# Second mixer of a two-block network: another order for gates, scans, pooling and output product

## The chip, the cores and the metric

The kernel runs on one core of a Trainium2 chip. The metric is the time on the device of one execution, in microseconds (us). The kernel before took 761.02 us, the median of three runs (760.86 to 761.23).

## The reference, cut to what matters

The program computes two transformer blocks over 256 tokens of 1024 channels, in float32. The change lies in the mixer of the second block, an mLSTM in two directions beside a multi-scale pooling, and in the product behind it:

```
proj = einsum('bsd,dp->bsp', h, w_in)
q, k, v, o, gates, u = split(proj)                       # 512, 512, 512, 512, 16, 512 columns
log_i = gates[:, 0] + b_igate
log_f = log_sigmoid(gates[:, 1] + b_fgate)
hm = mlstm_scan(q, k, v, log_i, log_f) forwards + backwards     # 4 heads of 128
hm = hm * rsqrt(mean(hm * hm, per head) + EPS) * g_head
y_a = sigmoid(o) * hm
mixed = window means of u (4 groups, windows 2, 4, 8, 16) - u
y_b = einsum('bsgc,gce->bsge', mixed, w_pool) * pool_scale
y = concatenate([y_a, y_b]) @ w_out
```

## The kernel before, in words

The five engines run five programs that are written out one after the other in `build` (`tensor_program`, `scalar_program`, `vector_program`, `gpsimd_program`, `sync_program`). Nothing schedules them: each engine does its instructions in the order in which its program names them, and semaphores (`wait_ge`, `then_inc`) hold it back. So an instruction that waits holds all that stands behind it on its engine.

**Products.** Tokens lie in two tiles of 128 (`t` = 0, 1). A weight matrix comes as slabs of 4 x 128 rows (1 MB each, five buffers, loaded by SyncE), and each slab is worked as two units of 2 x 128 rows. ScalarE rounds a unit to its high part (`highs`, L1116), VectorE subtracts that to get the low part (`lows`, L1735), and TensorE multiplies three times for each row block (high by high, high by low, low by high: L478, L479, L480). There are four unit buffers, so unit i waits for the products of unit i - 4. A matrix of 1024 rows and 512 columns has four units; for each group of units (`groups`, four units) TensorE does all units of tile 0 and then all of tile 1, so eight steps of six matmuls. ScalarE and VectorE split the next matrix's units during the second half of the steps, that of tile 1.

**Interleaving.** `products`, and on the other engines `walk`, are generators. `advance(chunk, n)` lets them do n steps, and what stands between two calls is worked in between. This is the order that the change edits.

**The second mixer** does its matrices in the order `q2`, `gu0` (16 gate columns and half of the pooling input u), `k2`, `v2`, `gu1` (the other half of u), `o2`, and then the output product `w_out2_0` and `w_out2_1`. Around them:

- *Gates.* VectorE copies the gate columns out of the bank (`empty_gu0`, L2235), adds the bias for both tiles (L2257), and lays the input gates out (L2262). ScalarE takes the absolute value (L1510), exp (L1512) and log (L1515), with two loads of function tables. VectorE finishes log-sigmoid (L2268), TensorE turns the gates to rows (L889, "gate_rows"), ScalarE copies them out (L1521), VectorE runs four scans along the tokens (L2276 to L2283), and TensorE turns the results back to columns (L966, "gate_cols").
- *Heads.* For each of the eight pairs of head and direction (`n`) TensorE makes the `decay` (bank 4 or 5, the two "tr" banks), ScalarE its exp, VectorE weighs the scores (`weigh`), TensorE makes `numerators` (bank 6 or 7, the two "aux" banks), VectorE divides (`head_out`), and ScalarE squares each head once both directions are in (`square_heads`).
- *Pooling.* For each of four groups `pooling_window` (L949) and `pooling_map` (L958) on the aux banks, which they share with the numerators; ScalarE copies between the two (`empty_window`), VectorE scales the result (`pool_scaled`, L2354).
- *Output.* GpSimd multiplies the heads by `g_head` (`gained_head`) and takes the power -1/2 of the mean squares (`power`), ScalarE takes sigmoid of o, VectorE multiplies (`gated`, L2370), TensorE turns (`turn_gated`, L530), ScalarE and VectorE split the result in high and low (L1127, L1756). The pooled half is split by `pooled_high` and `low_pooled` (L2361). `w_out2_0` starts with the rows of the pooled half (`starts=(4, 0)`).
- *Modulation rows.* `ada_row` (L2043) on VectorE adds up a second weight stream in between; TensorE sums it over the partitions (`ada_sum`).

Of the kernel before, what the change touches and what calls it, by code (L numbers as in the profile page):

```python
# [9 lines left out]
ALU = mybir.AluOpType  # L10
AX = mybir.AxisListType

P = 128
# [42 lines left out]
class WeightPlan:  # L56


    def __init__(self, raw):
        self.raw = raw  # L60
        self.slabs, self.units, self.chunks = [], [], {}
# [7 lines left out]
    def split(self, name, w, c0, n, starts=None, before=None):  # L69
# [13 lines left out]
        self.chunks[name] = units  # L83
# [8 lines left out]
    def groups(self, name):  # L92
        units = self.chunks[name]
        rest = len(units) % SPLIT_UNITS
        return ([units[:rest]] if rest else []) + [units[i:i + SPLIT_UNITS]
                                                   for i in range(rest, len(units), SPLIT_UNITS)]


def build(nc, io, out):
# [40 lines left out]
    with ExitStack() as ctx:  # L140
# [208 lines left out]
        for i in range(2):  # L349
            W.split(f"w_out2_{i}", io["w_out_2"][0], i * BANK, BANK, starts=(4, 0))  # L350
# [81 lines left out]
        def tensor_program():  # L432
# [451 lines left out]
            advance(chunk, 5)  # L884
# [6 lines left out]
            advance(chunk, 1)  # L891
# [49 lines left out]
            def pooling_window(g):  # L941
                key = ("window", g)
                bank = fill_next(key, "aux")
# [4 lines left out]
                for s in range(NT):  # L948
                    last = te.matmul(bank.ap[:, 0:T], u_pool[:, s, tile(g)], window[:, s, g, :],  # L949
                                     start=s == 0, stop=s == NT - 1)  # L950
                filled(key, last)

            def pooling_map(g):
                key = ("pool_map", g)
                bank = fill_next(key, "aux")
                taken(("window", g))
                pe.wait_ge(w_pool_landed, 16)
                filled(key, te.matmul(bank.ap[:, 0:T], wp[:, g, :], mixT[:, g % 2, :], start=True, stop=True))  # L958

            chunk = products("v2", uT_h, uT_l, mix2_inputs, pairs[1])  # L960
            advance(chunk, 1)
# [7 lines left out]
            advance(chunk, 1)  # L969
# [24 lines left out]
            pooling_window(0)  # L994
# [3 lines left out]
            pooling_window(1)  # L998
            advance(chunk, 1)
            pooling_map(0)  # L1000
            pooling_window(2)
            advance(chunk, 1)
            numerators(6)
            pooling_map(1)
            pooling_window(3)
            advance(chunk, 1)
            pooling_map(2)
            advance(chunk, 1)
            numerators(7)
            pooling_map(3)  # L1010
            advance(chunk, 1)
# [14 lines left out]
            advance(chunk, 1)  # L1026
# [79 lines left out]
        def scalar_program():  # L1106
# [397 lines left out]
            empty_qk("q2", 1)  # L1504
            finish(chunk)
# [1260 lines left out]
```

## Time and profile before

| | |
|---|---|
| median of 3 runs | 761.02 us (760.86 to 761.23) |
| profiled execution | 759.83 us |
| its span, first to last instruction | 758.5 us |
| mean granted TensorE clock | 0.991 of 2.4 GHz |
| TensorE busy | 711.2 us (94%) |
| VectorE, ScalarE, GpSimd busy | 521.5, 367.6 and 60.8 us |
| HBM | 195 GB/s over the span |

The profile comes from one execution, whose span lies 1.3 us under its own time. Times of rows are us from the span's start. TensorE's matmuls are pipelined: the distance from one start to the next is what a matmul costs, and the duration beside it is longer.

### The profile page before, as it was taken

How to read it: one execution, taken by the hardware profiler on the slowest of the kernel's cores; microseconds unless marked ns; L12 is line 12 of the kernel's file. 1: busy time of each engine (PE TensorE's matmuls, PEld its weight loads, DVE VectorE, ACT ScalarE, POOL GpSimd, SP SyncE). 2: the span in 40 equal slices, each digit the busy share in tenths (PEclk: the TensorE clock that was granted, in tenths of full speed). 3: DMA queues.
4: the chain of work that ended last, by engine and by line, in shares of the span. 5: the costliest groups of instructions: out<-in, count | busy, mean ns of one | idle time of the engine just before them, and what ended most of it. 6: DMA issues, size and time to landing. Idle time of an engine off the chain costs nothing.

```text
span 758.5 us, 9227 instructions
## 1 busy us (share of the span) xinstructions
PE 711.2 (94%) x3543; PEld 582.6 (77%) x3543; DVE 521.5 (69%) x798; ACT 367.6 (48%) x609; POOL 60.8 (8%) x100
## 2 busy tenths in 40 slices
PE   4899999999999999999999979899798999999996
PEld 3787886777777878888888858697677888887885
DVE  5664666655688777877677586765688677775745
ACT  4553555556445544353545435554454555533531
POOL 2452000300001100000000030001100000000000
PEclk9999999999999999999999989999999999999999
DMA  9858632332337687784867757464336555538451
GB/s 320 299 186 282 212 116 93 112 111 77 108 118 275 237 315 275 261 313 156 277 219 261 273 140 277 137 227 166 111 115 207 178 171 200 184 126 304 156 191 56
DMA packets 78716, 148.72 MB, mean 196 GB/s; under 512 B 3284, under 2 KB 13824, under 8 KB 78544
## 3 DMA queue, kind: packets, MB, share of 16 engines
q1 hardware_dynamic: 76464, 142.85, 54.3%
q0 software_dynamic: 1776, 4.58, 2.1%
q10 hardware_dynamic: 432, 0.70, 0.3%
q8 instruction: 28, 0.46, 0.3%
q14 instruction: 16, 0.13, 0.1%
HBM read 147.07 MB, written 1.05 MB: 195 GB/s over the span
## 4 chain that ended last, share of the span: by engine, by line
PE 72%; DVE 14%; ACT 5%; issue 3%; DMA 3%; POOL 2%; SPq 0%; DVEq 0%; ACTq 0%; POOLq 0%
PE bank L478 17%; PE bank L480 17%; PE bank L479 17%; PE bank L506 7%; DVE weights_low L1735 6%; PE bank L508 4%; ACT weights_high L1116 3%; PE bank L530 3%; PE bank L692 1%; DMA raw_weights<-in_w_in 1%; PE bank L727 1%; DMA raw_weights<-in_w_ff 1%; PE bank L797 1%; DVE ada_acc L2043 1%; DVE uT L1756 1%
## 5 line engine op out<-in xcount | busy, mean ns | idle before, releaser
L1735 DVE TENSOR_TENSOR weights_low<-raw_weights,weights_high 128x1024 fp32r<-128x1024 f32 (+4 forms) x222 | 257.6, 1177 | 141.7 <-ACT weights_high L1116 140.1
L1116 ACT ACTIVATE weights_high<-raw_weights 128x1024 fp32r<-128x1024 f32 (+4 forms) x222 | 224.2, 1021 | 165.7 <-PE bank L480 118.1
L478 PE MATMUL bank<-weights_high,uT 128*128 128x512 f32 (+4 forms) x560 | 223.3, 399 | 12.2 <-DVE weights_low L1735 6.1
L480 PE MATMUL bank<-weights_low,uT 128*128 128x512 f32 (+4 forms) x560 | 212.8, 380 | 0.0
L479 PE MATMUL bank<-weights_high,uT 128*128 128x512 f32 (+4 forms) x560 | 212.4, 379 | 0.0
L478 PEld LDWEIGHTS bank<-weights_high,uT 128*128 128x128 f32 x560 | 107.2, 191 | 35.4 <-DVE weights_low L1735 10.2
L480 PEld LDWEIGHTS bank<-weights_low,uT 128*128 128x128 f32 x560 | 106.8, 191 | 19.5
L479 PEld LDWEIGHTS bank<-weights_high,uT 128*128 128x128 f32 x560 | 107.1, 191 | 17.1 <-issue 1.7
L478 PE MATMUL bank<-weights_high,hidden_high 128*128 128x512 f32 x216 | 86.0, 398 | 0.4 <-DVE weights_low L1735 0.4
L480 PE MATMUL bank<-weights_low,hidden_high 128*128 128x512 f32 x216 | 84.1, 390 | 0.0
L479 PE MATMUL bank<-weights_high,hidden_low 128*128 128x512 f32 x216 | 84.1, 389 | 0.0
L506 PE MATMUL bank<-uT,weights_high 128*128 128x512 f32 x224 | 79.4, 399 | 0.0
L2043 DVE SCALAR_TENSOR_TENSOR ada_acc<-raw_weights,c_act,ada_acc 128x512 f32<-128x512 f32 x96 | 71.8, 748 | 1.9
L508 PE MATMUL bank<-uT,weights_low 128*128 128x256 f32 x224 | 62.9, 281 | 0.0
L506 PEld LDWEIGHTS bank<-uT,weights_high 128*128 128x128 f32 x224 | 42.1, 188 | 10.4
L478 PEld LDWEIGHTS bank<-weights_high,hidden_high 128*128 128x128 f32 x216 | 40.5, 188 | 9.8 <-issue 1.5
L479 PEld LDWEIGHTS bank<-weights_high,hidden_low 128*128 128x128 f32 x216 | 40.6, 188 | 9.1 <-issue 1.0
L480 PEld LDWEIGHTS bank<-weights_low,hidden_high 128*128 128x128 f32 x216 | 40.5, 188 | 8.6
L508 PEld LDWEIGHTS bank<-uT,weights_low 128*128 128x128 f32 x224 | 42.3, 189 | 0.0
L2556 POOL TENSOR_TENSOR stat<-stat,minus_half 128x1 f32<-128x1 f32 (+2 forms) x11 | 9.3, 844 | 368.0 <-DVE stat L1762 324.6
L530 PE MATMUL bank<-constants,xn 128*128 128x128 f32 x132 | 22.4, 297 | 16.1 <-DVE xn L1770 8.8
L1315 ACT ACTIVATE rows_c_d<-bank,score_negmax 128x128 f32<-128x128 f32 (+1 forms) x48 | 19.7, 416 | 35.0 <-DVE score_negmax L1944 33.1
(265 smaller groups left out, 635.0 us busy)
## 6 DMA issues: line engine op xcount, KB each, us to landing
raw_weights<-in_w_ff SPq DMA_DIRECT2D x32, 1024.0 KB, 5.3
raw_weights<-in_w_in SPq DMA_DIRECT2D x24, 1024.0 KB, 6.4
raw_weights<-in_w_ada SPq DMA_DIRECT2D x24, 1024.0 KB, 7.3
raw_weights<-in_w_gate SPq DMA_DIRECT2D x10, 1024.0 KB, 5.4
raw_weights<-in_w_up SPq DMA_DIRECT2D x10, 1024.0 KB, 5.7
raw_weights<-in_w_down SPq DMA_DIRECT2D x10, 1024.0 KB, 5.4
raw_weights<-in_w_out SPq DMA_DIRECT2D x8, 1024.0 KB, 5.0
raw_weights<-in_w_in SPq DMA_DIRECT2D x4, 528.0 KB, 5.8
```

Source lines behind the costliest of these rows:

```text
L478: te.matmul(dst, xh, wh, start=u["opens"] and j == 0, stop=False)
L479: te.matmul(dst, xl, wh, start=False, stop=False)
L480: last = te.matmul(dst, xh, wl, start=False, stop=u["closes"] and j == u["kn"] - 1)
L506: te.matmul(quad[m].ap[:, :], high[:, w_at, cols], in_hl[:, k, :, :], start=u["opens"] and j == 0, stop=ends, skip_group_check=True)
L508: last = te.matmul(quad[m].ap[:, 0:T], low[:, w_at, cols], in_hl[:, k, 0, :], start=False, stop=ends, skip_group_check=True)
L530: last = te.transpose(bank.ap[0:s.shape[1], i * P:i * P + s.shape[0]], s, ident[0:s.shape[0], 0:s.shape[0]])
L692: te.matmul(s, nqT[rows, h % HPG, tile(q)], kswT[rows, :, 0:width], start=True, stop=False, skip_group_check=True)
L1116: sc.activation(high[:, at, 0:u["kn"] * u["n"]].rearrange("p (k n) -> p k n", k=u["kn"]), W.view(u["slab"])[:, u["at"]:u["at"] + u["kn"], ...
L1315: last = sc.activation(e[:, c, :], s[:, c, :], ACT.Exp, bias=nmax[:, n % 4, c:c + 1], accum_out=sums4[:, n % 4, c:c + 1])
L1735: v.tensor_tensor(l, W.view(u["slab"])[:, u["at"]:u["at"] + u["kn"], :], h.bitcast(F32), ALU.subtract).then_inc(unit_low, 1)
L2043: v.scalar_tensor_tensor(sums, W.view(slab)[:, k % 4, :], c_act[:, k:k + 1], sums, ALU.mult, ALU.add).then_inc(ada_rows, 1)
L2556: gp_.tensor_tensor(cols, cols, minus_half[:, 0:n], ALU.pow).then_inc(inverse_rms, 1)
```

## The change

It edits only the second mixer and the first half of its output product.

- **Gates.** The bias is added for each tile as the gate columns leave the bank; VectorE makes minus the absolute value in one instruction, before it copies the rest of `gu0`. ScalarE loads exp's table with a dummy exp ahead of the split of `k2`'s units, and has no Abs. TensorE turns the gates after four steps of `k2` in place of five, and the scans' results after two steps of `v2` in place of one.
- **Scans.** VectorE does two `ada_row`s less ahead of the log-sigmoid, one unit split in place of three between the two pairs of scans, and `ada_scale(8)` and `new_x(0)` later, in `v2`.
- **Pooling.** Two groups share a bank: `pooling_windows` and `pooling_maps` twice each in place of four and four, on the tr banks, later in `o2`. ScalarE empties `gu1` ahead of the squares.
- **Output gate.** tanh(o/2) in place of sigmoid(o); the head's gain is multiplied by (1 + tanh) on VectorE (`gains`), GpSimd's `gained_head` goes; the factor 1/2 lies in the mean squares (times 4 before the power -1/2), which are worked in two parts, three heads and then the fourth.
- **Output product.** `w_out2_0` goes by groups of two units: two steps of tile 0, two of tile 1, and so on.

```diff
+        units, by = self.chunks[name], self.by[name]
+        rest = len(units) % by
+        return ([units[:rest]] if rest else []) + [units[i:i + by] for i in range(rest, len(units), by)]
...
-            W.split(f"w_out2_{i}", io["w_out_2"][0], i * BANK, BANK, starts=(4, 0))
+            W.split(f"w_out2_{i}", io["w_out_2"][0], i * BANK, BANK, starts=(4, 0), by=(2, SPLIT_UNITS)[i])
...
-            def pooling_window(g):
-                key = ("window", g)
-                bank = fill_next(key, "aux")
+            def pooling_windows(b):
+                key = ("windows", b)
+                bank = fill_next(key, "tr")
...
-            advance(chunk, 1)
+            advance(chunk, 2)
             turn_gated(0)
             advance(chunk, 2)
             turn_gated(1)
...
             chunk = walk("gu0", highs)
             advance(chunk, 2)
             empty_qk("q2", 1)
+            act.wait_ge(ones_set, 1)
+            sc.activation(dn[:, 0, 0:1], ones[:, 0:1], ACT.Exp)
             finish(chunk)
...
-            sc.activation(gates_abs, zf, ACT.Abs).then_inc(scalar_own, 1)
-            act.wait_ge(scalar_own, n_own[0] + 1)
-            sc.activation(gates_log, gates_abs, ACT.Exp, scale=-1.0).then_inc(scalar_own, 1)
+            sc.activation(gates_log, gates_abs, ACT.Exp).then_inc(scalar_own, 1)
...
-                sc.activation(so[:, t, :], f.ap[:, :], ACT.Sigmoid).then_inc(f.emptied, 1)
+                sc.activation(so[:, t, :], f.ap[:, :], ACT.Tanh, scale=0.5).then_inc(f.emptied, 1)
...
+            own(gates_of_mixer2(1))
+            v.scalar_tensor_tensor(gates_abs, zf, -1.0, zf, ALU.mult, ALU.min).then_inc(gates_biased, 1)
             empty_gu0(1)
...
+            def gains(t):
+                taken(("o2", t))
+                dve.wait_ge(head_gain_landed, 16)
+                v.scalar_tensor_tensor(so[:, t, :], so[:, t, :], 1.0, gh[:, :], ALU.add, ALU.mult).then_inc(gained2, 1)
+
+            def mean_squares(part, heads):
+                dve.wait_ge(head_squares, NT * heads.stop)
+                both = ms2.rearrange("p (t h) -> p t h", t=NT)[:, :, heads]
+                v.tensor_scalar(both, both, NORM_EPS, 4.0, ALU.add, ALU.mult).then_inc(variances, 1)
+                n_variances[0] += 1
...
-            for h in range(H2):
-                if h == 2:
-                    ada_open(10)
-                gained_head(h)
-            power(ms2, NT * H2)
+            ada_open(10)
+            for heads in (slice(0, H2 - 1), slice(H2 - 1, H2)):
+                power(ms2.rearrange("p (t h) -> p t h", t=NT)[:, :, heads],
+                      minus_half[:, 0:NT * (heads.stop - heads.start)].rearrange("p (t h) -> p t h", t=NT))
```

On VectorE, from the end of `gu0` through `k2`, the order before is this (L2235, L2236 empty `gu0`, L2043 is `ada_row`, L2257 the bias, L2268 the log-sigmoid, L2276 to L2278 the first scans):

```order
L2235 COPY gate_values<-bank 128x16
L2236 COPY pool_input<-bank 128x248
L2043 SCALAR_TENSOR_TENSOR ada_acc<-raw_weights,c_act,ada_acc 128x512 x2
L2257 TENSOR_TENSOR gate_values<-gate_values,gate_bias 128x32
L2262 COPY gate_padded<-gate_values 128x2x4 x2
L2043 SCALAR_TENSOR_TENSOR ada_acc<-raw_weights,c_act,ada_acc 128x512 x2
L2268 SCALAR_TENSOR_TENSOR gate_padded<-gate_values,gate_scratch 128x2x4 x2
L1735 TENSOR_TENSOR weights_low<-raw_weights,weights_high 128x1024
L2276 SCALAR_TENSOR_TENSOR gate_scans<-ones,gate_rows 32x256
```

and with the change this (L2233 is the bias, L2252 minus the absolute value, L2265 the log-sigmoid, L2275 the first scan):

```order
L2233 TENSOR_TENSOR gate_values<-bank,gate_bias 128x16
L2252 SCALAR_TENSOR_TENSOR gate_scratch<-gate_values 128x2x8
L2238 COPY pool_input<-bank 128x248
L2258 COPY gate_padded<-gate_values 128x2x4 x2
L2041 SCALAR_TENSOR_TENSOR ada_acc<-raw_weights,c_act,ada_acc 128x512 x2
L2265 SCALAR_TENSOR_TENSOR gate_padded<-gate_values,gate_scratch 128x2x4 x2
L2041 SCALAR_TENSOR_TENSOR ada_acc<-raw_weights,c_act,ada_acc 128x512 x2
L2275 SCALAR_TENSOR_TENSOR gate_scans<-ones,gate_rows 32x256
```

The bias and the absolute value have moved ahead of the copy and of the first two `ada_row`s, two more stand behind the log-sigmoid, and no split of a unit stands ahead of the scans.

On VectorE, from the fourth head's second direction to the start of `w_out2_0`, the order before (L2316 is that `head_out`, L2354 `pool_scaled`, L2361 `low_pooled`, L2370 `gated`):

```order
L2316 SCALAR_TENSOR_TENSOR heads_out<-bank,denominators,heads_out 128x128 x2
L2354 TENSOR_SCALAR pool_outT<-bank,vector_columns 128x256
L1735 TENSOR_TENSOR weights_low<-raw_weights,weights_high 128x1024
L2397 TENSOR_SCALAR stat<-stat 128x8
L2361 TENSOR_TENSOR uT<-pool_outT,uT 128x4x128
L2053 SCALAR_TENSOR_TENSOR late_rows<-bank,late_rows 128x512
L1735 TENSOR_TENSOR weights_low<-raw_weights,weights_high 128x1024
L2370 SCALAR_TENSOR_TENSOR heads_out<-heads_out,stat,sigmoid_o 128x128 x4
```

and with the change (L2313 is that `head_out`, L2374 `mean_squares`, L2368 `gains`, L2382 `gated`):

```order
L2313 SCALAR_TENSOR_TENSOR heads_out<-bank,denominators,heads_out 128x128 x2
L1733 TENSOR_TENSOR weights_low<-raw_weights,weights_high 128x1024
L2374 TENSOR_SCALAR stat<-stat 128x2x3
L2368 SCALAR_TENSOR_TENSOR sigmoid_o<-sigmoid_o,head_gain_row 128x512
L2361 TENSOR_TENSOR uT<-pool_outT,uT 128x4x128
L2374 TENSOR_SCALAR stat<-stat 128x2
L1733 TENSOR_TENSOR weights_low<-raw_weights,weights_high 128x1024 x2
L2382 SCALAR_TENSOR_TENSOR heads_out<-heads_out,stat,sigmoid_o 128x128 x4
```

The last pool scaling has gone ahead of `head_out`, the gain has come in ahead of `low_pooled`, and two splits of units now stand ahead of `gated` in place of one.

## Rows read from the trace of the kernel before

**Rows 1.** The page, part 4: the chain of waits, share by engine.
```profile
PE 72%; DVE 14%; ACT 5%; issue 3%; DMA 3%; POOL 2%; SPq 0%; DVEq 0%; ACTq 0%; POOLq 0%
```

**Rows 2.** Waits of TensorE, 460 to 553: line, releaser, us, times, longest.
```profile
PE bank L889 <- DVE gate_padded L2268: 1.9, 1, 1.9
PE bank L937 <- DVE pool_outT L2354: 1.8, 1, 1.8
PE bank L966 <- DVE gate_scans L2283: 1.4, 1, 1.4
PE bank L478 <- DVE uT L2361: 1.2, 1, 1.2
PE bank L530 <- DVE heads_out L2370: 1.1, 1, 1.1
PE bank L949 <- ACT pool_input L1574: 0.8, 1, 0.8
PE bank L949 <- DVE heads_out L2312: 0.7, 1, 0.7
PE bank L478 <- DVE weights_low L1735: 0.3, 1, 0.3
```

**Rows 3.** Timeline of TensorE in `k2` and `v2`: start, duration, line, idle before.
```profile
473.25 0.39 PE L480 MATMUL bank<-weights_low,uT 128*128 128x512 f32 x1
475.58 0.60 PE L889 MATMUL bank<-constants,gate_padded 128*64 128x128 f32 x4 [1.94 <-DVE gate_padded L2268]
...
482.63 0.39 PE L480 MATMUL bank<-weights_low,uT 128*128 128x512 f32 x1
484.46 0.55 PE L966 MATMUL bank<-constants,gate_scans 64*128 64x64 f32 x6 [1.44 <-DVE gate_scans L2283]
```

**Rows 4.** Timeline of VectorE, gates and scans.
```profile
469.82 0.17 DVE L2235 COPY gate_values<-bank 128x16 f32<-128x16 f32 x1
...
470.22 1.53 DVE L2043 SCALAR_TENSOR_TENSOR ada_acc<-raw_weights,c_act,ada_acc 128x512 f32<-128x512 f32 x2
...
479.62 2.36 DVE L1735 TENSOR_TENSOR weights_low<-raw_weights,weights_high 128x1024 fp32r<-128x1024 f32 x2
```

**Rows 5.** Timeline of ScalarE around the gates' tables.
```profile
461.92 0.60 ACT L1486 ACTIVATE q2T<-bank 128x512 f32<-128x512 f32 x1 [0.77 <-PE bank L530]
464.18 3.91 ACT L1116 ACTIVATE weights_high<-raw_weights 128x1024 fp32r<-128x1024 f32 x4 [1.66 <-PE bank L480]
...
473.65 1.28 ACT L1515 ACT_TABLE_LOAD   x1
474.94 0.21 ACT L1515 ACTIVATE gate_scratch<-gate_scratch 128x16 f32<-128x16 f32 x1
```

**Rows 6.** Timeline of TensorE in `o2`, the unit behind the first pooling product.
```profile
516.31 0.58 PE L478 MATMUL bank<-weights_high,uT 128*128 128x512 f32 x1
516.73 0.39 PE L479 MATMUL bank<-weights_high,uT 128*128 128x512 f32 x1
516.96 0.39 PE L480 MATMUL bank<-weights_low,uT 128*128 128x512 f32 x1
```

**Rows 7.** Timeline of VectorE in the output product and behind it.
```profile
540.07 1.13 DVE L2370 SCALAR_TENSOR_TENSOR heads_out<-heads_out,stat,sigmoid_o 128x128 f32<-128x128 f32 x4
541.12 0.68 DVE L2361 TENSOR_TENSOR uT<-pool_outT,uT 128x512 fp32r<-128x512 f32 x1
...
561.08 0.75 DVE L2423 SCALAR_TENSOR_TENSOR xn<-x,stat,late_rows 128x512 f32<-128x512 f32 x1 [0.67 <-POOL stat L2556]
```

**Rows 8.** Timeline of GpSimd, the power -1/2 of two and of eight columns.
```profile
447.22 0.72 POOL L2556 TENSOR_TENSOR stat<-stat,minus_half 128x2 f32<-128x2 f32 x1 [5.13 <-DVE stat L2170]
...
537.91 2.05 POOL L2556 TENSOR_TENSOR stat<-stat,minus_half 128x8 f32<-128x8 f32 x1 [1.56 <-DVE stat L2397]
```

**Rows 9.** Timeline of TensorE at the start of `q2`.
```profile
441.26 0.77 PE L478 MATMUL bank<-weights_high,uT 128*128 128x512 f32 x1 [1.17 <-DVE uT L1756]
441.82 0.63 PE L479 MATMUL bank<-weights_high,uT 128*128 128x512 f32 x1
```

More of the change, by code:

```diff
@@ L67, in slab, with split @@
         return i
-    def split(self, name, w, c0, n, starts=None, before=None):
+    def split(self, name, w, c0, n, starts=None, before=None, by=SPLIT_UNITS):
         rows = w.shape[0] // P
@@ L2254, in vector_program @@
             advance(chunk, 1)
-            taken(("gu0", 1))
-            dve.wait_ge(gate_bias_landed, 32)
-            v.tensor_tensor(gt[:, :, :, :, :], gt[:, :, :, :, :], gb[:, :, :, :].unsqueeze(1).to_broadcast([P, NT, 2, 2, H2]),
-                            ALU.add).then_inc(gates_biased, 1)
-            dve.wait_ge(gates_biased, 1)
-            dve.wait_ge(set2, 1)
-            for d in range(2):
-                v.tensor_copy(gp[:, :, 0, 32 * d:32 * d + H2], gt[:, :, d, 0, :])
-            ada_row(8, 6)
-            advance(chunk, 1)
-            ada_row(8, 7)
             dve.wait_ge(gate_logs, 1)
@@ L2321, in vector_program @@
             advance(chunk, 1)
+            ada_scale(8, row_f, ffn2_gain_landed)
+            ada_row(9, 0)
+            advance(chunk, 1)
             full("gate_cols")
@@ L2381, in vector_program @@
             head_out(5)
+            ada_row(9, 5)
+            advance(chunk, 1)
+            weigh(7)
             ada_row(9, 6)
+            pools_scaled(0)
+            head_out(6)
             advance(chunk, 1)
-            pool_scaled(0)
             ada_row(9, 7)
             advance(chunk, 1)
-            weigh(7)
-            head_out(6)
-            pool_scaled(1)
+            pools_scaled(1)
+            head_out(7)
             advance(chunk, 1)
-            pool_scaled(2)
-            advance(chunk, 1)
-            head_out(7)
-            pool_scaled(3)
-            advance(chunk, 1)
-            dve.wait_ge(head_squares, NT * H2)
-            v.tensor_scalar(ms2, ms2, NORM_EPS, None, ALU.add).then_inc(variances, 1)
-            n_variances[0] += 1
+            mean_squares(0, slice(0, H2 - 1))
+            gains(0)
             low_pooled(0)
-            ada_scale(9, row_f, ffn2_gain_landed)
+            mean_squares(1, slice(H2 - 1, H2))
             finish(chunk)
             gated(0)
+            low_pooled(1)
             def gated_added(name, h, t, ada, n_added):
```

181 lines of the change are left out of this document (86 added, 95 removed).

## The prediction

> **What bounds the kernel now.** I read the chain of waits first: TensorE carries 72% of what ended last [rows 1], so time is won by filling its gaps, and VectorE and ScalarE matter where it waits for them. Then its waits in the stretch that the change edits, from `gu0` to the end of the first output product [rows 2]. Each of them occurs once. The reader is to see that seven of the eight wait for something in the mixer's side work (gates, scans, pooling, head gating) and only the smallest, 0.3 us, for weights; the list names no DMA. The seven sum to 8.9 us of idle time. The timelines then show for each what the releaser stood behind.
>
> A wait costs somewhat more than its idle time, since a matmul counts as busy after the next could have started. In the two that rows 3 show, the last matmul before starts at 473.25 and 482.63, the next could start 0.23 us later (the distance in [rows 6], 516.73 to 516.96), and it starts at 475.58 and 484.46: 2.10 and 1.60 us lost for 1.94 and 1.44 idle. So I add 0.16 us to each wait.
>
> A unit of six matmuls at 0.23 us is one step of 1.37 us.
>
> **Gates: 2.1 us lost before, 0.4 left.** Before, VectorE does two `ada_row`s, 1.53 us, between emptying the gates and adding the bias, and ScalarE loads two tables of 1.28 us behind that [rows 4, 5]. With the change the bias is added where the copy stands, at 469.8, and one table is already there. From 469.8: bias, absolute value, exp, each about 0.2 us, one load of 1.28, log 0.2, log-sigmoid 0.2, and some 0.2 of hand-overs, end near 472.4 [rows 4, 5]. TensorE asks a step earlier than before, so at 473.5 - 1.4 = 472.1. It waits 0.4 us. The two `ada_row`s that still stand ahead of the log-sigmoid run from 470.6 to 472.1, beside the load, and so cost nothing; without that cover they would cost 1.5. Gain 1.7 us.
>
> The dummy exp loads its table on ScalarE between 462.5 and 464.0. There ScalarE is idle for 1.66 us before the split of `k2`'s units [rows 5], and load and exp need 1.28 + 0.21. So I count nothing. If the cover were gone, the splits and with them the 0.3 us wait that opens `k2` [rows 2] would grow.
>
> **Scans: 1.6 us lost before, nothing left.** Before, 8.9 us pass from turning the gates to turning the scans back [rows 3]. The change takes one unit split out of the middle (1.2 us, half of the row with two, [rows 4]) and an `ada_scale` of 0.7 (like the 0.68 of [rows 7]), and a split from ahead of the first scan, of which 0.7 lay on the way. The results are then ready some 6.3 us after 472.5, near 478.8. TensorE asks for them after two steps of `v2`; `v2` starts at 482.6 + 0.2 - 1.4 - 1.7 = 479.7, so it asks at 482.4. The spare time is 3.6 us. Gain 1.6 us. The splits that moved behind the scans must not be late: the second unit of `v2` is split at 479.8 and used at 481.0.
>
> **Pooling: 3.8 us lost before.** Its three waits are 0.8, 0.7 and 1.8 us idle [rows 2], with 0.16 each 3.8. All come from windows, maps and numerators taking turns on two banks, and from ScalarE squaring heads ahead of emptying `gu1`. On the decays' banks, the windows need exp of decays 6 and 7, which ScalarE ends well before, and the numerators have their banks to themselves. Also, a unit behind a pooling product starts 0.42 us late instead of 0.23 (516.31 to 516.73, [rows 6]); six units stand behind one before, three now: 0.6 us. The matmuls are the same. ScalarE's copies and VectorE's scalings halve in number and double in width; they lie beside other work.
>
> One new wait: `ada_sum(9)` needs the bank of the last numerators. Their `head_out` now stands behind a unit split and a pool scaling. From the first step of tile 1: ScalarE's split 1.0 [rows 5], VectorE's 1.2, scaling 0.7, `head_out` 1.1, sum 4.0 and 0.3 of hand-overs; TensorE needs 0.45 + 0.7 for the last maps and numerators and 2.8 for two steps, 3.9. That is 0.4 us. Gain 3.8 + 0.6 - 0.4 = 4.0 us.
>
> **Output product: 2.6 us lost before, 1.3 left.** The waits are 1.2 and 1.1 idle [rows 2], for the pooled half and for the gated heads. Before, the heads' way goes over GpSimd: gain of the fourth head, then eight powers in one instruction of 2.05 us [rows 8]. The change puts the gain on VectorE in two instructions of 0.75 (the 128x512 row of this form, [rows 7]), off the heads' last chain, and has six of the powers done early; the last two cost 0.72, and six lie between 0.72 and 2.05, by columns about 1.6 [rows 8]. Both end before VectorE comes to `gated`. What is late next: the pooled half of tile 0 stands behind a split, `mean_squares` and a `gains`, which leaves about 0.3 us of wait. `gated(0)` stands behind the last two splits. From the end of `o2` that is ScalarE 1.0, VectorE 1.2, `gated` 1.13 [rows 7] and 0.3 of hand-overs, 3.6; TensorE has two steps and the 0.3, so 3.0 and a wait of 0.6 to 0.7. Pairs of units then ask for the pooled half of tile 1 at once (`low_pooled(1)` follows `gated(0)`, 0.2), and for the second tile's heads just in time (0.1). Sum 1.3. Gain 1.3 us.
>
> tanh has no row. Between the widest other functions of ScalarE on 512 columns, 0.60 [rows 5], and the same with a table load of 1.28 before it, I take 0.6, since in the instruction order no load stands there. Sigmoid's load goes; it lay off TensorE's way, so I count nothing for it.
>
> **Sum.** 1.7 + 1.6 + 4.0 + 1.3 = 8.6 us. Behind `w_out2_0` nothing changes, and all of it is released by what came before, so it moves up as a whole. The profiled execution took 759.83 us: 751.2. The median of the runs shown stands 1.2 above that execution, so I forecast 752.4.
>
> *Bounds.* If all the new waits (0.4, 0.4, 1.3) stay away, the gain is 10.7, time 750.3. If VectorE comes one unit split (1.2 us) later at three of these places, `ada_sum(9)`, the pooled half and the heads, the gain is 5.0, time 756.0.
>
> **A rule against the change.** The load's row is 1.28 us and the next function starts 0.01 later (473.65 + 1.28 to 474.94, [rows 5]). The Trainium skill (ScalarE: Activation LUTs, What ACT_TABLE_LOAD costs) adds a drain of about 1.38 us to the load's 1.28, so 2.66 for every switch; by it the dummy exp would not fit into ScalarE's idle 1.66 and the sum would be about 1.2 us smaller. The row shows no such time.
>
> **Rivals.**
>
> *The waits move to VectorE.* Its work in `o2` and the output product is now in one chain (scaling, `head_out`, split, gain, pooled half, two splits, `gated`), where GpSimd took part before. For it: three of the four new waits end there. Against: VectorE had idle time in this stretch. Time 756.0, the upper bound above. Chance 0.20.
>
> *The dummy load is not hidden.* If ScalarE stood still as long again as the load behind it, `k2`'s splits would come 1.28 + 1.28 + 0.21 - 1.66 = 1.1 us later, and all of it would show at the opening of `k2`: 753.5. This is where the skill's drain would show. Against: the row above. Chance 0.04.
>
> *The gain is given back.* If weights were just in time, TensorE would wait for them instead, and the kernel would stay at 761. For it: all loads go through five buffers, each freed by VectorE. Against: no wait of this stretch names a DMA [rows 2], and buffers are freed earlier too. Chance 0.04.
>
> *Slower, by TensorE's clock.* At the start of `q2`, behind a wait of 1.2 us, a matmul's row is 0.63 us long [rows 9] in place of 0.39 [rows 6]: the clock was granted at 1.2 instead of 2.4 GHz. The new waits stand close together at the start of the output product. If they brought that about, each matmul would cost 0.24 us more; 42 of them eat the 8.6 us and 0.2% more. With both output products, 96 matmuls, at half clock: 752.4 + 23.0 = 775.4. Against: behind the first pooling product, which waited 0.8 us [rows 2], the rows are 0.39 long again [rows 6], and the waits that go were longer than those that come. Chance 0.04.
>
> **Chances.** Forecast 0.68, and with the first two rivals 0.92 for faster by over 0.2% (1.5 us, about what a measurement of this kernel can tell from no change). No change 0.04, slower 0.04. The range goes from just under the lower bound, 749.8, to just over the first rival, 756.2; about 0.2 lies outside, most of it between the first rival and no change.
>
> **What would show it.** TensorE's wait at the gates falls to about 0.4 us, that at the scans and all at the pooling products vanish, one of about 0.4 appears at `ada_sum`, and three or four of 0.1 to 0.7 at the output product. The gates are turned near 472.5, `w_out2_1` starts 8 to 9 us earlier, and what follows has the same length. ScalarE's splits of `k2` start at 464.2 still. A gates' wait over 1 us, splits of `k2` at 465, or waits over 1.5 us for `uT` in the output product would prove a step wrong; a second stretch of half clock, or waits for weights in `v2` to `o2`, would prove the forecast wrong.

## The result, and the profile after

| | before | after |
|---|---|---|
| median of four runs each, same chip | 760.94 us (759.42 to 761.23) | 749.08 us (747.81 to 749.51) |
| profiled execution, its span | 759.83 us, 758.5 | 749.51 us, 748.2 |
| mean granted TensorE clock there | 0.991 | 0.994 |
| TensorE busy | 711.2 us (94%) | 707.7 us (95%) |

The ratio is 0.985, with a 95% interval of 0.983 to 0.986. The change is faster, as forecast, but by 11.9 us where 8.6 were forecast, and 749.08 lies 0.7 us below the low end of the range.

First the chain of waits after (page, part 4), which answers to [rows 1]:

```profile
PE 76%; DVE 11%; DMA 4%; ACT 4%; issue 3%; POOL 2%; SPq 0%; ACTq 0%; DVEq 0%; POOLq 0%
```

TensorE carries more of the chain, VectorE less. Then TensorE's waits from 460 to 553, the whole list:

```profile
PE bank L530 <- DVE heads_out L2382: 0.4, 1, 0.4
PE bank L478 <- DVE weights_low L1733: 0.3, 1, 0.3
```

Before, the list has the eight lines of [rows 2] and a ninth, which the prediction left out. It is for the split of the first tile's gated heads:

```profile
PE bank L478 <- DVE uT L1756: 0.2, 1, 0.2
```

So 9.1 us of waits for the mixer's side work have become 0.4. TensorE's timeline after, at the places of [rows 3] and at the output product (start, duration, line, tiles, idle before):

```profile
470.46 0.39 PE L480 MATMUL bank<-weights_low,uT 128*128 128x512 f32 x1
470.98 0.60 PE L889 MATMUL bank<-constants,gate_padded 128*64 128x128 f32 x4
...
480.76 0.39 PE L480 MATMUL bank<-weights_low,uT 128*128 128x512 f32 x1
481.08 0.59 PE L972 MATMUL bank<-constants,gate_scans 64*128 64x64 f32 x6
...
526.18 1.13 PE L797 MATMUL bank<-ada_acc,ones 128*128 128x512 f32 x2
...
532.15 0.66 PE L530 MATMUL bank<-constants,heads_out 128*128 128x128 f32 x4 [0.44 <-DVE heads_out L2382]
...
535.66 0.60 PE L530 MATMUL bank<-constants,heads_out 128*128 128x128 f32 x4
```

From the last matmul ahead to the gates' turn 0.52 us now pass, where 0.23 would be none lost and [rows 3] had 2.33. The scans' turn, `ada_sum(9)` (L797) and the second tile's heads (535.66) follow without a wait.

**Where the time came from.** A stage's length is read off the starts of TensorE's matmuls in the timelines; all in us, the first three from the start of `k2`.

| kernel | gates' turn | `gu1` | `o2` | `o2` to `ada_sum(9)` | to `w_out2_0` | to `w_out2_1` | `k2` to `w_out2_1` |
|---|---|---|---|---|---|---|---|
| before | 9.03 | 31.00 | 44.35 | 24.09 | 3.58 | 13.64 | 85.66 |
| after | 5.87 | 27.69 | 41.04 | 20.03 | 2.53 | 12.97 | 76.57 |

9.09 us were won in these stages, and in both traces the clock is granted at 2.4 GHz throughout them. Behind them the stage up to the next turn is as long as before (10.89 us from `w_out2_1` in both). Profile to profile the difference is 10.3. The other 1.2 us are none of the change's: `k2` starts at 466.55 before and at 465.11 after, 1.4 us earlier, and the rest behind `w_out2_1` is 0.2 us longer after. In the eighteen traces here, the start of `k2` lies between 464.6 and 467.3 and follows no kernel (the changed one had 465.11, 466.78 and 466.19), so it belongs to the execution.

### The profile page after: what moved, and what is told of

The parts are those of the page before. It is cut to its first block, busy times and chain, and to the rows that moved or that the text cites. A ratio compares the mean times of both kernels' runs of the same rounds, so it can differ in the third digit from the quotient of the medians.

```text
span 748.2 us, 9221 instructions
## 1 busy us (share of the span) xinstructions
PE 707.7 (95%) x3543; PEld 579.9 (78%) x3543; DVE 522.2 (70%) x799; ACT 366.6 (49%) x606; POOL 58.7 (8%) x97
## 4 chain that ended last, share of the span: by engine, by line
PE 76%; DVE 11%; DMA 4%; ACT 4%; issue 3%; POOL 2%; SPq 0%; ACTq 0%; DVEq 0%; POOLq 0%
PE bank L478 18%; PE bank L480 17%; PE bank L479 17%; PE bank L506 7%; DVE weights_low L1733 5%; PE bank L508 4%; PE bank L530 3%; ACT weights_high L1116 3%; PE bank L692 1%; DMA raw_weights<-in_w_in 1%; DMA raw_weights<-in_w_gate 1%; PE bank L727 1%; PE bank L797 1%; DMA raw_weights<-in_w_ff 1%; DVE ada_acc L2041 1%
## 5 line engine op out<-in xcount | busy, mean ns | idle before, releaser
L478 PE MATMUL bank<-weights_high,uT 128*128 128x512 f32 (+4 forms) x560 | 222.0, 396 | 11.9 <-DVE weights_low L1733 7.2
L2566 POOL TENSOR_TENSOR stat<-stat,minus_half 128x1 f32<-128x1 f32 (+2 forms) x12 | 10.1, 843 | 393.2 <-DVE stat L1760 324.5
```

Of the source, the lines that this page charges most:

```text
L478: te.matmul(dst, xh, wh, start=u["opens"] and j == 0, stop=False)
L2566: gp_.tensor_tensor(cols, cols, halves, ALU.pow).then_inc(inverse_rms, 1)
```

## The experiments

In this table the kernel before has all 65 of its executions, the changed one all 15. The column on the clock is (1 - mean granted clock) x span, averaged over the executions that come with both (61 and 15; 4 to 7 of each experiment): a stretch of S us at 1.2 in place of 2.4 GHz lowers that mean by S/2 of the span. Over a few executions it is good to about 0.5 us. It is no measure of lost time by itself, since it counts half clock also where TensorE does nothing: in each of the eighteen traces the last 7 us or so, behind TensorE's last matmul, hold 0.8 to 2.2 us of it.

| kernel | median us | ratio to before, 95% | (1 - clock) x span, us |
|---|---|---|---|
| before | 759.6 | | 7.2 |
| after | 749.5 | 0.985, 0.986, 0.988 (three comparisons) | 5.3 |
| gates and scans alone | 756.5 | 0.993 to 0.997 | 5.8 |
| pooling alone | 754.3 | 0.991 to 0.995 | 5.7 |
| output edits undone | 752.0 | 0.989 to 0.992 | 6.2 |
| groups of two undone | 752.4 | 0.988 to 0.992 | 6.0 |
| no early table | 749.2 | 0.983 to 0.987 | 6.0 |
| absolute value back, no early table | 750.0 | 0.983 to 0.988 | 5.1 |
| absolute value back, early table | 748.5 | 0.982 to 0.987 | 5.1 |
| late gates | 750.7 | 0.987 to 0.991 | 5.3 |
| later gates, two runs | 755.5 and 755.1 | 0.993 to 0.996, 0.991 to 0.995 | 8.5 and 8.9 |
| later gates, filled | 752.1 | 0.986 to 0.991 | 6.0 |
| carried on | 748.9 | 0.983 to 0.987 | 5.8 |
| carried on, no early table | 749.6 | 0.984 to 0.988 | 5.1 |

### The two kernels again

> The kernel before once more, unchanged. The two traces so far differ by 1.4 us already where k2's products start (466.55 before, 465.11 after), ahead of everything that the change edits. Theory 1 (executions differ by themselves in the first stretches): the ratio to the kernel before is 1.000 within 0.002, and k2 starts anywhere between 464 and 468 us. Theory 2 (the changed program is faster also outside the stretch that it edits): k2 starts at 466.5 or later in every execution of this program.

> The changed kernel once more, unchanged, on the same chip. Theory 1: the ratio is that of the 9.1 us which the stretch from k2's start to w_out2_1's start lost in the trace, 752/761 = 0.988 (0.986 to 0.990), and k2 starts anywhere between 464 and 468 us. Theory 2: the ratio is 0.985 again (0.983 to 0.986), and k2 starts at 465.2 us or earlier.

> The change again, as the measure for this call: 749.5 us (747.8 to 752.2 as in the runs so far), mean granted clock 0.992 to 0.993.

Before: 759.73 us (757.66 to 762.19, 12 runs). After: 749.49 (747.81 to 752.23, 5 runs) and 750.47 (746.34 to 752.51, 6 runs). Both kernels spread over some 6 us, far more than the three runs of before had shown. Over all executions the gain is 10.1 us between the medians. Theory 1 holds for the start of `k2`: in its second trace the changed kernel has it at 466.78, later than either trace of before (466.55, 466.72). The ratios, 0.986 and 0.988, can't tell the theories apart.

The trace of the repeated kernel before has something that the first had not, behind the gates' wait (timeline of TensorE):

```profile
475.75 0.87 PE L889 MATMUL bank<-constants,gate_padded 128*64 128x128 f32 x4 [1.93 <-DVE gate_padded L2268]
476.28 0.77 PE L478 MATMUL bank<-weights_high,uT 128*128 128x512 f32 x1
476.85 0.63 PE L479 MATMUL bank<-weights_high,uT 128*128 128x512 f32 x1
477.28 0.63 PE L480 MATMUL bank<-weights_low,uT 128*128 128x512 f32 x1
```

The wait is the one of [rows 3], but behind it matmuls take 0.63 us, the length of [rows 9], until 479: the clock is granted at 1.2 GHz. From the gates' turn to `gu1` this trace has 23.40 us, the first one 21.97. So in this execution a wait cost 1.4 us more than its length. This became the second theory.

### One part alone, one part undone

Gates and scans alone: the hunks on `k2`, `v2`, `gates_of_mixer2` and the scans, with everything else as before. Pooling alone: the hunks on windows, maps and their copies, with what moves past them.

> Only the gates' and scans' part of the change, on the kernel before. By my sum TensorE's waits at the turn of the gates (1.9 idle) and at the turn of the scans (1.4) go, all but 0.3: from k2's start to o2's start 41.0 us as with the whole change, in place of 44.35, and from there to w_out2_1's start 41.3 as before: 3.3 us less, ratio 0.9957. Rival (what is won is lost again at the pooling, since that waits for VectorE and ScalarE and not for TensorE): the same 3.3 up to o2, but o2 and the first output product longer by 1 to 3 us, ratio 0.997 to 1.000.

> Only the pooling's part, on the kernel before (sigmoid, GpSimd's gains and groups of four units stay). By my sum the three waits of 0.8, 0.7 and 1.8 go and three restarts: from o2's start to ada_sum(9) 20.0 us in place of 24.1, 4.0 us less; the output product still waits 1.2 and 1.1 or up to 1 us more, since TensorE comes to it 4 us earlier while the heads' way over GpSimd is as long. Total gain 3 to 4 us, ratio 0.995 to 0.996. Rival (the pooling's waits were there only because VectorE was late, and come back at the output product): the output product waits 4 us more, ratio 0.999 to 1.001.

> The change with its third part undone: the output gate is a sigmoid of ScalarE again, the gains of the gate are made by one unit in the old place, and the product with w_out2 goes by four column groups for both row tiles; gates, tables, scans and pooling stay as changed. Theory 1 (each part is worth the TensorE waits of its own stage): from the start of k2 to the second tile's product as in the change up to the rank-one sum (41.0 + 20.0 us), then 2.5 and 14.8 us as in the run with pooling alone, together 78.4 us against 76.5 in the change: 1.9 us over the change, about 751.4 us where the change has 749.5 (ratio 0.988). Rival (the stages lean on each other: an earlier o2 finds VectorE behind, as with the gates alone, where o2 took 1.6 us more): 753.0 us (ratio 0.991).

| kernel | gates' turn | `gu1` | `o2` | `o2` to `ada_sum(9)` | to `w_out2_0` | to `w_out2_1` | sum |
|---|---|---|---|---|---|---|---|
| gates and scans alone | 5.86 | 27.65 | 41.01 | 25.70 | 3.39 | 13.66 | 83.76 |
| pooling alone | 9.04 | 31.02 | 44.37 | 20.03 | 2.49 | 14.81 | 81.70 |
| output edits undone | 5.86 | 27.64 | 41.00 | 20.02 | 2.49 | 14.80 | 78.31 |

Each part brings what it brings in the whole: 3.3 us up to `o2`, 4.1 in `o2`, and the output edits 78.31 - 76.57 = 1.7. The forecast of 78.4 for the last kernel is met in the trace; its median, 752.0, stands 2.5 over the changed kernel's, between the 751.4 of the forecast and the 753.0 of the rival, so it is the trace that decides. Pooling alone leaves one long wait at the output product, TensorE's list from 460 to 553:

```profile
PE bank L530 <- DVE heads_out L2370: 2.2, 1, 2.2
PE bank L889 <- DVE gate_padded L2267: 1.9, 1, 1.9
PE bank L972 <- DVE gate_scans L2282: 1.4, 1, 1.4
```

The 1.1 us had become 2.2: an earlier product meets the old way of the gate. With the gates alone `o2` took 1.6 us more than before. Its waits are the old ones (1.8, 0.8 and 0.7); what is new is the clock. Stretch and length, busy time of PE, PEld, DVE, ACT and POOL, then the granted clock (1.00 is 2.4 GHz), DMA share and GB/s:

```profile
525.00:531.00 6.00, 4.22 (x20) 3.35 (x20) 2.77 (x4) 4.03 (x5) 0.00 (x0) 0.94 0.49 183
531.00:534.20 3.20, 3.20 (x9) 2.43 (x9) 1.48 (x6) 0.70 (x4) 0.72 (x1) 0.58 0.65 195
534.20:540.00 5.80, 3.78 (x14) 2.17 (x12) 4.70 (x10) 3.64 (x5) 2.04 (x1) 1.00 0.19 75
```

Half clock again, behind the pooling's 1.8 us wait. The profiled execution was the one with the lowest mean clock of the seven (0.988, the others 0.991 and 0.994). My rival of "stages that lean on each other" was the wrong reading of the same 1.6 us: where that wait is gone too (output edits undone), `o2` takes 20.02.

### Groups of two

```
- W.split(f"w_out2_{i}", io["w_out_2"][0], i * BANK, BANK, starts=(4, 0), by=(2, SPLIT_UNITS)[i])
+ W.split(f"w_out2_{i}", io["w_out_2"][0], i * BANK, BANK, starts=(4, 0), by=SPLIT_UNITS)
```

> The change with one thing undone: the first row tile's product with w_out2 goes by four column groups, as before, not by two. Theory 1 (the split of the second half of the heads is ready only after the first unit of four groups would ask for it, so two groups a unit give VectorE the time): TensorE waits some 1.4 us for weights or heads inside the first tile's product, 12.95 us become 14.4, and the time is 750.9 (ratio 0.9886). Rival (the gain of this stage came from the output gate and the gains alone): no wait comes back, 749.5 (ratio 0.9863).

14.46 us from `w_out2_0` to `w_out2_1`, as expected, and then 1.6 more in `w_out2_1` (12.53 us to the next turn instead of 10.89), which I hadn't expected. The median is 2.9 us over the changed kernel. TensorE's waits from 526 to 548:

```profile
PE bank L478 <- DVE uT L1754: 1.6, 1, 1.6
PE bank L478 <- DVE weights_low L1733: 1.3, 1, 1.3
PE bank L530 <- DVE heads_out L2382: 0.5, 1, 0.5
```

The first is for the split heads of tile 0, which with groups of two have the second tile's first two units to be made in. The second stands within `w_out2_1`, whose units are split late. Up to the turn behind `w_out2_1` this kernel takes 78.02 + 12.53 = 90.55 us, the one with all output edits undone 78.31 + 10.88 = 89.19: without this one number the rest of the part is worse than none in the traces. The medians (752.4 and 752.0) can't tell the two apart.

### The early table

```
- act.wait_ge(ones_set, 1)
- sc.activation(dn[:, 0, 0:1], ones[:, 0:1], ACT.Exp)
```

> The change without the early exponential whose only use is that the table is loaded ahead of the gates' turn. Theory 1 (the load is hidden in a gap of ScalarE): the load of 1.28 us falls between gates and exponential, the gates reach TensorE 1.3 us later, a wait of about 1.3 us stands at their turn, the scans have 3.6 us to spare and don't wait: 750.8 us (ratio 0.988). Rival A (a load also drains the engine, as I had as a bound): 2.7 us, 752.2 (ratio 0.990). Rival B (the early load brings nothing, since the gates have slack): 749.5 (ratio 0.9863).

Nothing comes back: the gates' turn at 5.87 us, 749.2. ScalarE's timeline in this kernel shows why:

```profile
464.78 3.91 ACT L1116 ACTIVATE weights_high<-raw_weights 128x1024 fp32r<-128x1024 f32 x4 [1.66 <-PE bank L480]
468.71 1.28 ACT L1510 ACT_TABLE_LOAD   x1
470.83 0.22 ACT L1510 ACTIVATE gate_scratch<-gate_scratch 128x16 f32<-128x16 f32 x1 [0.84 <-DVE gate_scratch L2249]
471.06 1.28 ACT L1513 ACT_TABLE_LOAD   x1
```

The load for the exponential starts at 468.71, 0.02 us behind the splits, while the exponential itself waits for VectorE until 470.83. Here the load stands ahead of its function's wait. So it lay on the gates' way before only because the absolute value stood in front of it, and that has to wait for the gates. Two kernels put this to the test. They take the absolute value back to ScalarE, and differ by the early exponential:

```
+ sc.activation(gates_abs, zf, ACT.Abs).then_inc(scalar_own, 1)
...
- v.scalar_tensor_tensor(gates_abs, zf, -1.0, zf, ALU.mult, ALU.min).then_inc(gates_biased, 1)
```

> The change without the early exponential, and with the absolute value of the gates on ScalarE again instead of VectorE. Theory 1 (the exponential's table is loaded as soon as ScalarE comes to it, ahead of the exponential's own wait; so what put the load on the gates' way in the kernel before was the absolute value in front of it, which has to wait for the gates): the load of 1.28 us stands behind the absolute value, the gates' turn comes 1.3 us later (7.2 instead of 5.9 us after the start of k2), a wait of 1.4 us stands there, and the time is 1.3 us over the change's, 750.8. Rival (the load stands ahead here too, or the gates have slack): no wait, 749.5.

> The same with the early exponential. Theory 1: here it does what it was written for, the table is there when the absolute value is done, and the gates' turn stands at 5.9 to 6.1 us after the start of k2; time 749.5 to 749.7. Rival (the absolute value brings a table of its own, so that the exponential's has to be loaded again): as without the early exponential or later, 750.8 or more.

The gates' turn stands at 7.17 us without the early exponential and at 5.88 with it; the medians are 750.0 and 748.5. ScalarE without it:

```profile
470.60 0.22 ACT L1510 ACTIVATE gate_scratch<-gate_values 128x16 f32<-128x16 f32 x1 [1.94 <-DVE gate_values L2232]
470.83 1.28 ACT L1512 ACT_TABLE_LOAD   x1
472.13 0.22 ACT L1512 ACTIVATE gate_scratch<-gate_scratch 128x16 f32<-128x16 f32 x1
472.36 1.28 ACT L1515 ACT_TABLE_LOAD   x1
```

and with it, where only the logarithm's load is left behind the absolute value:

```profile
468.91 0.22 ACT L1513 ACTIVATE gate_scratch<-gate_values 128x16 f32<-128x16 f32 x1 [1.94 <-DVE gate_values L2235]
469.15 0.22 ACT L1515 ACTIVATE gate_scratch<-gate_scratch 128x16 f32<-128x16 f32 x1
469.39 1.28 ACT L1518 ACT_TABLE_LOAD   x1
```

So the change removes this load from the gates' way twice. In the traces either edit alone is worth 1.3 us, and the other on top of it nothing.

The load does not stand ahead for every function. The next exponential, `exp_minus_m`, waits for `gate_columns`, which VectorE ends at 482.42 in the changed kernel, and there the load comes behind the wait:

```profile
482.50 1.28 ACT L1558 ACT_TABLE_LOAD   x1 [2.51 <-DVE gate_columns L2325]
```

It comes so in all eighteen traces. What decides between the two, no run here shows.

### Does a wait cost clock?

Late gates: two `ada_row`s go ahead of the log-sigmoid. Later gates: ten small instructions more, the `for` below.

```
+ ada_row(8, 6)
+ ada_row(8, 7)
  dve.wait_ge(gate_logs, 1)
+ for d in (0, 1) * 5:
+     own(v.scalar_tensor_tensor(gp[:, :, 1, 32 * d:32 * d + H2], zf[:, :, d, :], 0.0, gates_log[:, :, d, :],
+                                ALU.min, ALU.subtract))
...
  last.then_inc(gates_padded, 1)
- ada_row(8, 6)
- ada_row(8, 7)
```

> The change with two ada_rows of VectorE (1.53 us together) moved from behind the log-sigmoid to ahead of it. The gates then reach TensorE 1.4 us later, so a wait of about 1.5 us stands again at their turn, as in the kernel before, and nothing else moves: from the start of k2 to the second tile's product 78.0 us instead of 76.5. Theory of the waits alone: 750.9 (1.4 over the change). Theory that a wait in this stretch also brings TensorE's half clock behind it in some executions: beside the 1.4 us up to 1.4 us more in the mean of the runs, with a mean granted clock 0.001 to 0.002 lower than in the change's runs of the same call, and in the profile perhaps a stretch of 0.63 us matmuls behind the gates' turn.

> The same with ten more tiny instructions of VectorE (each 128x8, repeating the log-sigmoid's last step, one waiting for the other) ahead of the gates' turn, some 2 us: a wait of 3 to 4 us at the turn; the scans' spare time of 3.6 us is nearly used up by it. Theory of the waits alone: 3.0 to 3.7 us over the change. Theory of waits and half clock: 1 to 1.5 us more than that in most executions, seen as a stretch of 0.63 us matmuls behind the gates' turn in the profile.

Late gates: a wait of 1.7 us, 78.07 us from `k2` to `w_out2_1` (1.5 more than the change), a median of 750.65 where the change has 750.47 in this comparison and 749.5 over all, no half clock in the trace and no lower mean clock. Here the trace bears out the theory of the waits alone; the medians are too close to tell. Later gates are another matter (TensorE's timeline):

```profile
474.38 1.03 PE L889 MATMUL bank<-constants,gate_padded 128*64 128x128 f32 x4 [3.69 <-DVE gate_padded L2270]
475.06 0.78 PE L478 MATMUL bank<-weights_high,uT 128*128 128x512 f32 x1
475.64 0.63 PE L479 MATMUL bank<-weights_high,uT 128*128 128x512 f32 x1
476.06 0.63 PE L480 MATMUL bank<-weights_low,uT 128*128 128x512 f32 x1
```

The gates' turn is 9.44 - 5.87 = 3.6 us later, and from there to `gu1` it takes 24.42 us instead of 21.82: 2.6 us more at half clock. To see that TensorE's standing still does it, and not what stands behind the turn, the same kernel got matmuls into the wait:

```
  bank = fill_next("gate_rows", "aux")
+ for i in range(14):
+     te.matmul(bank.ap[:, 0:2 * T].rearrange("p (k t) -> p k t", k=2), uT_h[:, 0, tile(0)], uT_h[:, 0:2, 0:T],
+               start=True, stop=True)
  pe.wait_ge(gates_padded, 1)
```

> The kernel with the late gates again, as the measure for the filled one: 755.5 us, mean clock 0.988 to 0.990, a stretch of 0.63 us matmuls behind the gates' turn. If there is none this time, the half clock is a matter of chance even behind 3.7 us.

> The kernel with the late gates, and 14 matmuls of 512 columns, whose results are overwritten, in front of TensorE's wait for the gates: TensorE works through most of the 3.7 us and waits for the rest. The gates are no earlier. If the half clock behind the turn comes from TensorE's standing still, it goes: no 0.63 us matmuls behind the turn, 21.8 instead of 24.4 us from the turn to gu1, a mean clock of 0.992 to 0.994 instead of 0.989, and a time 2 to 3 us under that of the late gates, some 752.9 where those have 755.5. Rival (the half clock there has another cause, such as what stands behind the turn): the stretch and the time stay, 755.5.

On the same chip the later gates take 755.14 us (753.92 to 755.72), the filled ones 752.1 (750.13 to 753.0). TensorE's timeline of the filled kernel:

```profile
470.71 3.33 PE L887 MATMUL bank<-uT 128*128 128x512 f32 x14
474.49 0.63 PE L892 MATMUL bank<-constants,gate_padded 128*64 128x128 f32 x4 [0.44 <-DVE gate_padded L2273]
474.87 0.47 PE L478 MATMUL bank<-weights_high,uT 128*128 128x512 f32 x1
475.18 0.39 PE L479 MATMUL bank<-weights_high,uT 128*128 128x512 f32 x1
```

The gates come no earlier (the turn is 9.36 us after the start of `k2`, against 9.45), but the matmuls behind are 0.39 us long, and the turn to `gu1` takes 21.80 us. Matmuls that nobody reads made the kernel 3.0 us faster. The Trainium skill (TensorE: Matmul & The Clock Gate, HAM oscillation — how this bites in real kernels) describes a kernel in which waits for data between short batches of matmuls bring the clock down again each time. The traces here agree for waits of 3.7 us, in both executions profiled. Shorter ones did it at times: 1.93 us at the gates and 1.8 in `o2` did, each in one execution; 1.94 and 1.8 us in another, and 1.7 and 2.2 us in other kernels, did not.

### Carried on

What is left after the change are 0.3 us at the gates' turn and 0.4 at the heads. So the turn goes one step back, the splits of the second tile's heads go one step forward, and VectorE makes `gated(0)` and `low_pooled(1)` ahead of `o2`'s last low split.

```
- advance(chunk, 4)
+ advance(chunk, 5)
  bank = fill_next("gate_rows", "aux")
...
- finish(chunk)
+ advance(chunk, 1)
  gated(0)
  low_pooled(1)
...
  gated(1)
+ finish(last_of_o2)
```

> The change carried on: the gates' turn stands one step later in k2; VectorE makes the first tile's gated heads and the second tile's low half of the pooled rows ahead of its last low split of o2's weights; and the splits of the second tile's heads stand one step earlier on ScalarE and VectorE. Theory 1 (what is left in the mixer are two waits, 0.3 us ahead of the gates' turn and 0.4 to 0.6 us for the heads): 0.9 us less than the change, 748.6 (ratio 0.985). Rival (VectorE's low split that was moved back is then what TensorE waits for): 749.5 or more (ratio 0.9863 or more).

> The change carried on as in the earlier run, and without the early exponential, which that call showed to bring nothing: the scalar engine's table is loaded ahead of the wait for the gates either way. From the start of k2 to the second tile's product 75.6 us as there, 0.9 less than the change of this call: 748.6 if that has 749.5. Rival (the two were tied, and the load now delays a split of the earlier order): 76.5 or more, no gain over the change.

From `k2` to `w_out2_1` they take 75.62 and 75.68 us, 0.9 less than the change, as expected, and of the mixer's waits none is left. TensorE's whole list from 460 to 553 in the first:

```profile
PE bank L478 <- DVE weights_low L1733: 0.3, 1, 0.3
```

The medians, 748.9 and 749.6 (750.5 for the change beside the second), can't tell 0.9 us from nothing in four or five runs each. The gain rests on the traces.

## Why the prediction was right in its terms and short in its sum

**Gates and scans: right in size, wrong in cause for one piece.** 1.7 + 1.6 = 3.3 us were forecast, 31.00 - 27.69 = 3.31 measured. The wait left at the gates is 0.3 us (0.4 forecast), the scans are done at 477.2 and asked for at 481.08, 3.9 us to spare (3.6 forecast). But "one table is already there" does not hang on the dummy exp: without it the load was out of the way as well, because the absolute value had left ScalarE, and that I hadn't priced at all. (Between the pairs of scans stood two unit splits before, not three as the description of the change has it; the forecast counted two, from [rows 4].) The dummy load itself was hidden, as forecast. ScalarE's timeline after:

```profile
460.49 0.60 ACT L1486 ACTIVATE q2T<-bank 128x512 f32<-128x512 f32 x1 [0.76 <-PE bank L530]
461.10 1.28 ACT L1507 ACT_TABLE_LOAD   x1
462.40 0.20 ACT L1507 ACTIVATE denominators<-ones 128x1 f32<-128x1 f32 x1
462.74 3.90 ACT L1116 ACTIVATE weights_high<-raw_weights 128x1024 fp32r<-128x1024 f32 x4
```

The load begins 0.01 us behind the copy ahead and the function 0.02 behind the load, so no drain shows here either. The splits begin 2.25 us after that copy did; before it was 2.26 [rows 5].

**Pooling: right in sum, in part by luck.** 4.0 forecast, 24.09 - 20.03 = 4.06 measured. The new wait of 0.4 at `ada_sum(9)` stayed away, if only just: the last `head_out` ends at 526.13 and `ada_sum(9)` starts at 526.18. Without it the forecast would have been 4.4, so waits and restarts brought 0.3 less than reckoned, and the two misses cancel.

**Output product: right in kind, 0.4 small.** 1.3 forecast, (3.58 + 13.64) - (2.53 + 12.97) = 1.72 measured. The missing piece is the wait that the prediction left out of its list: at the first tile's split heads 0.58 us passed from one start to the next (542.91 to 543.49) in place of 0.23, 0.35 lost, and that is gone. `gated(0)` leaves 0.44 us of idle time, with its 0.16 the 0.6 to 0.7 of the forecast; the pooled half of tile 0 costs 0.18 (528.30 to 528.71, in place of 0.23) where 0.3 was forecast; the small waits at `low_pooled(1)` and at the second tile's heads are not in the list. tanh takes 0.58 us and no load (0.6 taken):

```profile
523.07 0.58 ACT L1596 ACTIVATE sigmoid_o<-bank 128x512 f32<-128x512 f32 x1
```

Together 9.1 against 8.6. None of the rivals happened: 0.4 us is all that TensorE waits for VectorE's side work, weights are waited for no longer than before (0.3 us at the opening of `k2`), and the clock did not fall behind the new order. The rival on the clock also had its price wrong: it took 0.24 us a matmul from the durations (0.63 - 0.39); from start to start half clock costs 0.20 (0.43 in place of 0.23, 476.85 to 477.28 in the second trace of before).

**The step that failed is the last one, from the gain to the time.** "The median of the runs shown stands 1.2 above that execution, so I forecast 752.4." That takes the distance between one profiled execution and the median of three for a constant that belongs to the kernel. It belongs to the execution. The profiled execution after stands 0.4 above its median, not 1.2 below. The forecast missed by 752.4 - 749.08 = 3.3 us, and of these 0.5 are the stages (9.1 for 8.6). The other 2.8 are executions: 1.2 that were added, 0.4 by which the median after lies below its profile, and 1.2 by which the two profiled executions differ outside the stages. Without the 1.2, and with the range as wide as it was, 748.6 to 755.0 would have held the result.

Something in the sum was missing as well: a wait was counted as its idle time and 0.16 us, and half clock stood in the prediction only as a way to lose. In the second trace of before it made the same stretch 87.13 us in place of 85.66; in the three traces after there is none of it in the stretch. Three traces have the gates' wait as it was (both of before and the one with pooling alone), and one of them half clock behind it, for 1.5 us; three have the pooling's (both of before and the one with the gates alone), and one of them half clock behind it, for 1.6. If a third is the share in all executions, that adds some 1.0 us to the 9.1, an estimate from four traces. The mean spans of all executions differ by 758.5 - 748.3 = 10.2 us (standard error 0.5).

The mean clock points the same way, 7.2 us before and 5.3 after in the column above, but its 1.9 us can't be booked as time won. Beside the idle end of each trace, 3.6 to 5.5 us of it lie ahead of `k2`, and so of every wait that the change takes away, and it overstates where the loss is known: 1.7 for the 1.5 us of the second trace of before, 3.3 for the 2.6 of the later gates.

That a wait brings half clock is shown for one of 3.7 us, by filling it. For the shorter ones before, half clock is seen behind them in two traces; I didn't fill those, so that the wait is the cause there is likely and not shown.

The first comparison's 11.9 us are larger by another 1.8: its four executions of before stood at 760.94, where 65 have a median of 759.6, and those of after 0.4 under the median of 15. With 759.6 as the base, the 8.6 us of the forecast would have given 751.0 for a measured 749.5. The range was too narrow for its base as well: three runs within 0.4 us, of a kernel that spreads over six.

## What to carry to other kernels

Forecast a difference from a difference: a base of three runs, or of one profiled execution, carries its own chance into the time, so put a range around the base too, not only around the gain. Price a wait on TensorE by its length and by the clock that may fall behind it, and look at several executions for stretches of 0.63 us matmuls. Look in the timeline whether a table is loaded ahead of its function's wait or behind it: where it is ahead, as at the gates' exponential, keep a function that waits for the same data (here the absolute value) from standing in front of it, and no warming call is needed; where it is behind, as at `exp_minus_m`, no run here tried what helps. Where two tiles wait for late operands, the size of the groups by which they take turns decides how late these may be: here undoing the groups cost 3.1 us in the trace, more than the 1.7 of the whole output part.

## What the runs showed of the hardware that I had not expected

- A table load can start while the function that it serves still waits for its operand: 468.71 against 470.83 us. Another, for `exp_minus_m`, starts only behind the wait, at 482.50 us.
- Matmuls whose results are thrown away paid: 14 of them in a wait of 3.7 us, 755.1 to 752.1 us.
- Half clock behind a wait of about 1.9 us comes in one execution and not in the next, with the same program and the same wait (1.93 and 1.94 us).
- GpSimd's powers of six and two columns took 2.86 us together (1.7 and 1.2, where 1.6 and 0.7 were forecast), and one of eight took 2.05 [rows 8]. Two calls cost more than one; they end at 530.32, ahead of `gated(0)` at 530.97, so that did not matter:

```profile
527.46 2.86 POOL L2566 TENSOR_TENSOR stat<-stat,minus_half 128x6 f32<-128x6 f32 x2 [26.89 <-DVE stat L2374]
```
